# Sums for the fast matrix product moved from GpSimd to VectorE

**Profile.** The page is one execution under the profiler, slowest core; times in us unless marked ns, Lnnn a source line. Parts: engine busy times, 40 slices in busy tenths (PEclk is TensorE's granted clock), DMA queues, the critical chain, the costliest instruction groups (busy, mean ns, idle before and its releaser), DMA issues. The chain is left out here.

```text
span 990.8 us, 16666 instructions
## 1 busy us (share of the span) xinstructions
PE 964.2 (97%) x6360; PEld 859.3 (87%) x6360; DVE 682.7 (69%) x945; ACT 438.7 (44%) x688; POOL 355.9 (36%) x232
## 2 busy tenths in 40 slices
PE   9999999999999999999989999999999999999996
PEld 8789999998888888777978788888999999888885
DVE  6599998997534364775756874459999998753344
ACT  7555455545422223555723233354555555543331
POOL 0767767670012151000102004377776767000002
PEclk9999999999999999999989999999999999999998
DMA  6323333322232244112211113233333232222222
GB/s 203 119 95 103 109 112 100 117 95 83 94 93 96 95 131 136 65 47 66 74 39 65 64 65 107 85 107 106 114 99 124 88 127 85 85 92 79 97 95 86
DMA packets 30638, 95.07 MB, mean 96 GB/s; under 512 B 4112, under 2 KB 7344, under 8 KB 30592
## 3 DMA queue, kind: packets, MB, share of 16 engines
q1 hardware_dynamic: 28400, 90.98, 28.4%
q0 software_dynamic: 896, 2.39, 0.9%
q10 hardware_dynamic: 1296, 1.07, 0.3%
HBM read 92.00 MB, written 2.42 MB: 95 GB/s over the span
## 5 line engine op out<-in xcount | busy, mean ns | idle before, releaser
L1376 DVE TENSOR_TENSOR w_lo<-raw,w_hi 128x1024 fp32r<-128x1024 f32 (+3 forms) x130 | 187.2, 1440 | 167.4 <-ACT w_hi L1002 167.3
L1002 ACT ACTIVATE w_hi<-raw 128x1024 fp32r<-128x1024 f32 (+3 forms) x130 | 134.2, 1032 | 208.8 <-PE ps L508 208.8
L506 PE MATMUL ps<-xg_hi,w_hi 128*128 128x256 f32 (+1 forms) x552 | 188.1, 341 | 4.1 <-DVE w_lo L1376 2.5
L508 PE MATMUL ps<-xg_hi,w_lo 128*128 128x256 f32 (+1 forms) x552 | 184.4, 334 | 0.0
L507 PE MATMUL ps<-xg_lo,w_hi 128*128 128x256 f32 (+1 forms) x552 | 184.2, 334 | 0.0
L506 PE MATMUL ps<-s_hi,sum_hi 128*128 128x256 f32 x576 | 159.8, 277 | 2.2 <-ACT snap L1095 2.1
L507 PE MATMUL ps<-s_lo,sum_hi 128*128 128x256 f32 x576 | 159.3, 277 | 0.0
L508 PE MATMUL ps<-s_hi,sum_lo 128*128 128x256 f32 x576 | 159.2, 276 | 0.0
L507 PE MATMUL ps<-h_lo,w_hi 128*128 128x512 f32 x330 | 128.4, 389 | 0.0
L506 PEld LDWEIGHTS ps<-xg_hi,w_hi 128*128 128x128 f32 x552 | 104.3, 189 | 24.1 <-issue 13.5
L508 PEld LDWEIGHTS ps<-xg_hi,w_lo 128*128 128x128 f32 x552 | 104.4, 189 | 10.9
(11 more groups left out here) (240 smaller groups left out, 1906.8 us busy)
## 6 DMA issues: line engine op xcount, KB each, us to landing
raw<-up_w SPq DMA_DIRECT2D x50, 512.0 KB, 4.2
raw<-down_w SPq DMA_DIRECT2D x38, 512.0 KB, 3.3
raw_u<-up_w SPq DMA_DIRECT2D x36, 512.0 KB, 3.4
raw<-t_w SPq DMA_DIRECT2D x18, 512.0 KB, 3.3
raw<-out_w SPq DMA_DIRECT2D x8, 512.0 KB, 3.3
raw<-nat_w SPq DMA_DIRECT2D x6, 576.0 KB, 3.9
x<-xT SPq DMA_DIRECT2D x8, 256.0 KB, 6.0
out<-x SPq DMA_DIRECT2D x8, 256.0 KB, 2.2
```

What stands on the lines that cost most here:

```text
L506: pe.matmul(out_ap, a[0], b[0], start=first, stop=False, skip_group_check=resumed)
L508: return pe.matmul(out_ap, a[1], b[0], start=False, stop=last, skip_group_check=resumed)
L1002: act.activation(dst, raw[:, slot(s), 0:w], ACT.Copy).then_inc(hi_ready, 1)
L1376: dve.tensor_tensor(lo, raw[:, slot(s), 0:w], hi, ALU.subtract).then_inc(lo_ready, 1)
```

**Old kernel.**

| | before |
|---|---|
| median time | 993.24 us |
| time of the profiled execution | 992.66 us |
| its span | 990.8 us |
| TensorE (PE) busy | 964.2 us, 97% |
| VectorE (DVE) busy | 682.7 us, 69% |
| ScalarE (ACT) busy | 438.7 us, 44% |
| GpSimd (POOL) busy | 355.9 us, 36% |

**Task.**

```python
x = x + 0.5 * swiglu(rms_norm(x, ffn1_norm[l]), ffn1_gate[l], ffn1_up[l], ffn1_down[l])
x = x + hybrid_mixer(rms_norm(x, mix_norm[l]), ...)
x = x + 0.5 * swiglu(rms_norm(x, ffn2_norm[l]), ffn2_gate[l], ffn2_up[l], ffn2_down[l])
return rms_norm(x, final_norm)

def swiglu(h, w_gate, w_up, w_down):        # h: 512 x 1024, w_gate, w_up: 1024 x 2816
    return (jax.nn.silu(h @ w_gate) * (h @ w_up)) @ w_down
```

**Change tried.** GpSimd keeps T1 and T3 of each unit. T2 and T4 are added by VectorE, T2 after the addition that makes C11 of the unit before, T4 after C12 of the unit before that. The S blocks are made by VectorE in pair 1: ScalarE writes only four scaled tiles (`a1`, after the first SiLU) instead of eight, and VectorE scales the other four inside scalar_tensor_tensor, with a negated copy of the gain for S4. VectorE's C21 moves behind the scaling of C11. In the first FFN, slab 4 is split with pair 1, after those four tiles, instead of ahead of the first SiLU.

```diff
+        neg_gain = sb("neg_gain", [P, 4, KT])
...
-        xg = h[:, 5:5 + KT, :]
-        s_raw = h[:, 13:21, :].rearrange("p (j a) s -> p j (a s)", a=2).rearrange("p j (q t) -> p j q t", t=HALF)
+        a1 = h[:, 8:12, :]
+        s_raw = h[:, 12:20, :].rearrange("p (j a) s -> p j (a s)", a=2).rearrange("p j (q t) -> p j q t", t=HALF)
...
-                pool.wait_ge(t1_ready, v + (FAST * f + 1))
-                pool.tensor_tensor(t_raw[:, T2, :], t_raw[:, T1, :], raw_u[:, b, HW:UPW], ALU.add).then_inc(t2_ready, 1)
-                pool.wait_ge(t3_ready, v + (FAST * f + 1))
-                pool.wait_ge(t2_ready, v + (FAST * f + 1))
-                pool.wait_ge(lo_ready, 2 * i + (s + 1))
-                pool.tensor_tensor(raw_u[:, b, 0:HW], t_raw[:, T2, :], raw[:, slot(s), HW:UPW], ALU.add)\
-                    .then_inc(t4_ready, 1)
-
-            def activation_sums(f):
-
-                a11, a21 = (xg[:, 0:HK, half_tokens(t)] for t in range(2))
-                a12, a22 = (xg[:, HK:KT, half_tokens(t)] for t in range(2))
-                s1, s2, s3, s4 = (s_raw[:, :, q, :] for q in (S1, S2, S3, S4))
-                pool.wait_ge(xg_ready, KT * (f + 1))
-                for n, (out_ap, in0, in1, op) in enumerate((
-                        (s1, a22, a21, ALU.subtract), (s3, a11, a21, ALU.subtract), (s2, a11, a22, ALU.add),
-                        (s4, a11, a12, ALU.subtract), (s2, a21, s2, ALU.subtract), (s4, s1, s4, ALU.add))):
-                    if n >= 4:
-                        pool.wait_ge(s_made, 6 * f + n - 1)
-                    pool.tensor_tensor(out_ap, in0, in1, op).then_inc(s_made, 1)
 
             def unit_sums(f, up0):
-                activation_sums(f)
...
-            def scaled_x(gi, k):
-                act.activation(xg[:, k, :], x[:, k, :], ACT.Copy, scale=gain[:, gi, k:k + 1]).then_inc(xg_ready, 1)
...
-                    if m + f and not (m == 1 and f == 0):
+                    if m + f:
                         split_hi(s + 2)
                     if m == 0:
                         if f == 0:
                             split_hi(s + 3)
                         root(2 * f)
-                        split_hi(s + (3 if f else 4))
-                        for k in range(0 if f else HK, KT):
-                            scaled_x(gi, k)
+                        if f:
+                            split_hi(s + 3)
                         copy_rms(2 * f)
                     act.wait_ge(gate_scaled, PLAIN * f + m + 1)
                     act.activation(gate_s[:, m % 2, :], gate_s[:, m % 2, :], ACT.Silu).then_inc(silu_done, 1)
                     if m and m < PLAIN - 1:
                         split_hi(s + 3)
+                    if m == 0:
+                        for j in range(HK):
+                            act.activation(a1[:, j, :], x[:, j, :], ACT.Copy, scale=gain[:, gi, j:j + 1])\
+                                .then_inc(a1_ready, 1)
                     if m == 2:
-                        act.wait_ge(s_made, 6 * (f + 1))
+                        act.wait_ge(s_made, HK * (f + 1))
...
-            for k in range(HK):
-                scaled_x(0, k)
...
+                gi = 2 * f
+
+                def s_operands():
+
+                    for j in range(HK):
+                        dve.wait_ge(a1_ready, HK * f + j + 1)
+                        dve.scalar_tensor_tensor(s_raw[:, j, S1, :], x[:, HK + j, HALF:S], gain[:, gi, HK + j:HK + j + 1],
+                                                 a1[:, j, HALF:S], ALU.mult, ALU.subtract).then_inc(s_diff, 1)
+                    dve.tensor_tensor(s_raw[:, :, S3, :], a1[:, :, 0:HALF], a1[:, :, HALF:S], ALU.subtract)
+                    dve.wait_ge(s_diff, (HK + 1) * f + HK)
+                    dve.scalar_tensor_tensor(s_raw[:, :, S2, :], s_raw[:, :, S1, :], -1.0, a1[:, :, 0:HALF],
+                                             ALU.mult, ALU.subtract).then_inc(s_diff, 1)
+                    dve.wait_ge(s_diff, (HK + 1) * (f + 1))
+                    for j in range(HK):
+                        dve.scalar_tensor_tensor(s_raw[:, j, S4, :], x[:, HK + j, 0:HALF],
+                                                 neg_gain[:, gi, HK + j:HK + j + 1], s_raw[:, j, S2, :],
+                                                 ALU.mult, ALU.subtract).then_inc(s_made, 1)
+
                 def pair(m):
                     b = m % 2
                     s = up0 + 2 * m
                     if m == 0:
                         split_lo(s + (2 if f else 3))
                         invert(2 * f)
-                        split_lo(s + (3 if f else 4))
+                        if f:
+                            split_lo(s + 3)
                         dve.wait_ge(rinv_ready, 2 * f + 1)
                     dve.wait_ge(slab_used, s + 1)
                     dve.tensor_tensor(gate_s[:, b, :], ps[:, b, :], rinv[:], ALU.mult).then_inc(gate_scaled, 1)
-                    if m > (f == 0):
+                    if m:
                         split_lo(s + 2)
                     if m == PLAIN - 1:
+                        t2(0, 0)
+                        t4(0, 0)
                         ga(0, 0)
                         gb(0, 0)
                     dve.wait_ge(slab_used, s + 2)
@@ -1421,11 +1421,28 @@
                     dve.tensor_tensor(h[:, m, :], gate_s[:, b, :], ps[:, 2 + b, :], ALU.mult).then_inc(h_ready, 1)
                     if m and m < PLAIN - 1:
                         split_lo(s + 3)
+                    if m == 1:
+                        s_operands()
                     if m == 2:
                         for j in range(HK):
                             dve.wait_ge(s_hi_ready, HK * f + j + 1)
                             dve.tensor_tensor(s_lo[:, j, :, :], s_raw[:, j, :, :], s_hi[:, j, :, :], ALU.subtract)\
                                 .then_inc(s_lo_ready, 1)
+
+                def t2(i, b):
+
+                    v = 2 * i + b
+                    dve.wait_ge(t1_ready, v + (FAST * f + 1))
+                    dve.tensor_tensor(t_raw[:, T2, :], t_raw[:, T1, :], raw_u[:, b, HW:UPW], ALU.add)\
+                        .then_inc(t2_ready, 1)
+
+                def t4(i, b):
+
+                    v = 2 * i + b
+                    dve.wait_ge(t3_ready, v + (FAST * f + 1))
+                    dve.wait_ge(t2_ready, v + (FAST * f + 1))
+                    dve.tensor_tensor(raw_u[:, b, 0:HW], t_raw[:, T2, :], raw[:, slot(up0 + 2 * PLAIN + b), HW:UPW],
+                                      ALU.add).then_inc(t4_ready, 1)
 
                 def ga(i, b):
                     dve.wait_ge(ga_hi, 2 * i + b + (FAST * f + 1))
@@ -1486,13 +1503,16 @@
                     dve.wait_ge(slab_used, 2 * i + (s + 1))
                     dve.tensor_tensor(gate_s[:, b, 0:HALF], ps[:, C_BANK[b], 0:HALF], snap[:, 0, :], ALU.add)\
                         .then_inc(c11_added, 1)
-                    if prev:
-                        c21(*prev)
+                    if following:
+                        t2(*following)
                     dve.wait_ge(c11_added, v + (FAST * f + 1))
                     dve.tensor_tensor(gate_s[:, b, 0:HALF], gate_s[:, b, 0:HALF], rinv[:, 0:HALF], ALU.mult)\
                         .then_inc(c11_scaled, 1)
                     if prev:
+                        c21(*prev)
                         c12(*prev)
+                    if following:
+                        t4(*following)
                     gc(i, b)
...
+            dve.wait_ge(gain_loaded, 16)
+            dve.tensor_scalar(neg_gain[:], gain[:], -1.0, None, ALU.mult)
```

More of the change, by code:

```diff
@@ L291, in build_layer @@
         c12_done, c22_done = sem("c12_done"), sem("c22_done")
-        xg_ready, s_made, s_hi_ready, s_lo_ready = (sem(n) for n in ("xg_ready", "s_made", "s_hi_ready", "s_lo_ready"))
+        a1_ready, s_diff, s_made, s_hi_ready, s_lo_ready = (sem(n) for n in (
+            "a1_ready", "s_diff", "s_made", "s_hi_ready", "s_lo_ready"))
         silu_done, h_ready = sem("silu_done"), sem("h_ready")
```

**Estimate beforehand.** The prediction took TensorE to bound the kernel, with nothing to win inside the fast units; +3.9 us for slab 4 and -3.5 us at the entries gave +0.4, 993.6 us, range 989.5 to 999.5 us.

**Effect.** The kernel now needs 5.5% more time.

The kernel became slower: 1047.85 us (1046.56 to 1049.59) against 993.29 us, a ratio of 1.0551 (95% interval 1.0533 to 1.0570), 54.6 us more. The predicted range was 989.5 to 999.5 us.

A forecast was written before the change was run, and what follows sets the result against it.

The forecast's parts named there:

- VectorE must only stay under 9.7 us: Fast units: TensorE has no gap at 9.7 us per unit, so nothing can be won there if VectorE's work stays below that.
- the 9.1 to 9.3 that was forecast: Fast units: VectorE's summed work per unit in us, after two more additions and less stretching, leaving TensorE full.
- The ring as the slower case, at 9.9 us and +7 us: Fast units: T4 waits for T3, a transfer and the later low part; 9.9 us over 36 units gives about 1000.5 us.
- undisturbed 0.7 us: Fast units: time of each of the two 512-column additions VectorE takes over, about 0.7 us when undisturbed.
- Stretching beside GpSimd: Fast units: four VectorE subtractions took 1.98 us each beside GpSimd, 1.22 alone; GpSimd's work per unit falls by about half.
- The new stall on slab 4, 3.9 us: First FFN's entry: slab 4, split after the first SiLU and four scaled tiles, is ready at 37.6 us, costing +3.9 us.
- 3.5 us won back at the entries: Entries of both FFNs: of 5.2 us of waits on low parts and snapshots, 3.5 us should go.
- 2.7 us of the snapshot waits: Entries of both FFNs: the share of the 3.3 us of snapshot waits that was taken to lie there.
- The sum: Whole kernel: +3.9 us for slab 4 less 3.5 us at the entries gives +0.4 us, 993.6 us.

**Why the prediction was wrong.**

**The main cause.** The change put T2, a sum for a coming unit v, on VectorE ahead of C21 of unit v-2, the second half of that unit's gate product. T2 waits for T1 on GpSimd, and T1 for the weight load of unit v. C21 in turn releases ScalarE's SiLU, behind which ScalarE and VectorE make the high and low parts of GC (the weight blocks with T4) of unit v-1, and the low part releases the weight load of unit v+1. So unit v-2 could not be finished before the load of unit v had landed, and the load of unit v+1 was not issued before that: a ring of 11.26 us per unit, read off the trace, where TensorE needs 9.7 us. The two FFNs have 36 fast units. With T2 moved three instructions down on VectorE, behind C21 and C12, and nothing else changed, the kernel took 996.97 us instead of 1047.85. With C21 alone moved ahead of T2 it took 1000.05 us. With the kernel before and only T2, T4 and C21 placed so, it took 1043.26 us: the ring alone costs 49.6 us of the 54.6, 32 times 1.54 us. The Trainium skill, in "PSUM — Partial Sum Buffer", section "Engine vs sequencer instructions", says that VectorE's queue is strictly first in, first out; the trace agrees, since the scaling of C11 started only at 159.52 us, at T2's end, though the C11 sum it reads had been made by 156.99 us.

**"VectorE must only stay under 9.7 us" in the fast units.** This is the step that failed: the prediction took the units as safe as long as VectorE's work per unit stayed under TensorE's time, and put the order of that work at nothing. It compared the sum of VectorE's durations with TensorE's, and that sum was about right: 8.7 us per unit in the kernel with T2 further down, below the 9.1 to 9.3 that was forecast. But a sum of durations says nothing about what an instruction in an ordered queue keeps waiting behind it. VectorE was idle for 11 of 50 us in the changed kernel while each unit took 11.24 us.

**The ring as the slower case, at 9.9 us and +7 us.** As the strongest slower case the prediction named a loop from a transfer over T3 and T4 to the low part that releases the next transfer. The family of cause was right, the ring was not: it ran over T2, C21, the SiLU and the high part of GC. GC's own inputs (T4 of the same unit) were long ready; what it waited for was its turn on ScalarE, behind the SiLU. That round measures 11.26 us instead of 9.9. The prediction also took T2 at its undisturbed 0.7 us; placed right behind T1 it started as GpSimd started T3, and took 1.77 on average of nine units.

**Stretching beside GpSimd.** That VectorE gets time back when GpSimd does less was right: between 100 and 200 us the low part of a slab (VectorE's subtraction of its high part) fell from 1.92 us on average to 1.22, the last multiplication of a unit (gate by up) from 1.78 to 0.68. How much T2's own stretch costs was seen by cutting T3 to 16 columns: T2 took 0.69 us, a unit 10.13 instead of 11.24 us, the kernel 1012.05 us. The Trainium skill, in "SBUF — State Buffer", section "Who interferes with whom", states that a VectorE instruction with two SBUF inputs contends with a GpSimd instruction that reads SBUF, and that the contention for the port pair the two share is an exclusive lock. The trace agrees as far as it goes: T3 ran from 157.76 to 159.04 us and T2 ended at 159.60, its stretch of 1.1 us being nearly T3's 1.28.

**The new stall on slab 4, 3.9 us.** The prediction priced the later split of slab 4 in the first FFN at the time TensorE waits for it. The wait itself came as forecast: TensorE was idle for 4.63 us where it had been idle for 0.73 us before, 3.9 us more. The price was larger. With the S blocks alone on VectorE the same wait was followed by twelve matmuls at 1.2 GHz, 2.4 us more, and the kernel took 999.14 us; with slab 4 split early again 991.73: 7.4 us. The term of the sum that took the wait for the whole price was too small: wait and clock make 6.3 us, and 1.1 stay open.

**3.5 us won back at the entries.** The prediction counted on 3.5 of 5.2 us of waits. It read 2.7 us of the snapshot waits as lying at the entries; these are 2.1 (1.4 and 0.7), and the other two, 0.6 us each, belong to the last unit of each FFN and stayed. With the S blocks alone nothing was won back: the waits on snapshots and low parts were 5.9 us, apart from slab 4's, against 5.8. With T2 and T4 also on VectorE, and T2 in the later place, 3.0 us of snapshot waits were left and the low parts' 2.5 were gone, 2.8 us less in all; so something was won only once T2 and T4 had moved too. Against that, each run with the S blocks on VectorE has a wait of TensorE near its start, for a low part of the first slabs, of 0.6 to 1.9 us (1.3 us in this run), which the kernel before and the run with T2, T4 and C21 alone don't have; the prediction put it at nothing, and its cause stays open.

**The sum.** The block of T2, T4 and C21 alone costs 4.87%, the S part with the late slab 0.47%; together 5.3%, where 5.51% was measured. How much of the rest is an effect of the two together, or of the measurements, stays open.

**What to carry to other kernels.**

Before an operation moves to another engine, write down what stands behind it in that engine's order and who waits for those; if one of them, through any engine, releases the input of the moved operation's next turn, the loop runs at the length of that ring, however idle the engines are. An instruction that prepares a later turn belongs behind those that finish the earlier one: here three places in the queue were worth 51 us. When all engines grow less busy at the same clock and one wait appears once per turn, add up the starts along the ring; it gives the period.

**What the runs showed of the hardware.**

- TensorE, idle for 4.63 us in a stretch that it otherwise filled, came back at a granted clock of 0.50 (1.2 GHz) in the run with the S blocks alone, and from 38.1 to 43.3 us the matmuls of 512 columns started 0.43 us apart instead of 0.23. With T2 moved down the same wait of 4.63 us was followed by three matmuls at the full pace, from 38.38 us on, and only then by a stretch with starts 0.43 us apart, from 39.19 to 42.18 us.
- Shorter gaps had no steady effect. The 1.3 us per unit of the changed kernel left the clock at 1.00, and so did its longest wait in the units, 3.2 us; with T2, T4 and C21 alone a wait of 2.8 us came with a granted clock of 0.96 from 60 to 100 us. With the S blocks alone a wait of 2.0 us in that stretch left it at 1.00; with slab 4 early as well, a wait of 2.0 us came with 0.96.
- A VectorE addition of 512 columns from two SBUF inputs took 0.69 us alone and 1.77 us when it started with GpSimd's addition of the same size; GpSimd's T1, an addition of the same size, took 1.32, 2.37 and 2.26 us in three successive units of the kernel before, by how it fell against VectorE's low part of the slab: started 0.1 us ahead of it (148.69 us) T1 took 1.32 us and the low part 2.31; started together with it (158.61 us) T1 took 2.37 and the low part 1.22.
